# One packed load of columns at the start, and the first work of two mixers moved into the input projection

## What was changed

Three things. First, the vectors, the identity, `iota16` and `strip_sum` arrive as columns in one load of 128 x 688 words (packed when the inputs are laid out), so the 17 loads, the four transposes and the four copies at the start are gone. Second, the exponents, Exp and factors of the first level (m = 64) move from the mixers into tiles 4 and 5 of the input projection. Third, for the first group of stick-breaking heads, PE's scores move behind tile 5 of the projection, and ACT's logs and DVE's losses to the end of the projection's block, ahead of the barrier.

```diff
+    columns_in = sb("columns", [P, COLUMNS])
+    vcol = columns_in[:, 0:4 * P].rearrange("p (g n) -> p g n", g=4)
+    ident = columns_in[:, 4 * P:5 * P]
...
         @block.sync
         def _(sp):
-            def small(dst, src):
-                sp.dma_start(dst, src).then_inc(loaded.sem, 16)
-                loaded.base += 16
-            small(vrows[V_C:V_C + 8, 0, :], a["c"].rearrange("a (r p) -> (a r) p", p=P))
...
-            small(strip_sum[:], a["k_strip_sum"])
+            sp.dma_start(columns_in[:], a["columns"]).then_inc(columns_loaded.sem, 16)
             weights.first_loads(sp)
...
-            pe.wait_ge(loaded.sem, loaded.base)
-            for g, n in enumerate(group_rows):
-                pe.transpose(ps[:, 0, g * P:g * P + n], vrows[0:n, g, :], ident[0:n, 0:n]) \
-                    .then_inc(pe_done.sem, 1)
...
+    def level_exponents(dve, v, m, B, E):
+
+        nb = 1024 // (2 * m)
+        (b_lo, b_hi), (e_lo, e_hi) = level_halves(B, m), level_halves(E, m)
+        mid = b_lo[:, :, m - 1:m].to_broadcast([P, nb, m])
+        v.link(dve.tensor_tensor(e_hi, b_hi, mid, ALU.subtract))
+        dve.tensor_tensor(e_lo, mid, b_lo, ALU.subtract).then_inc(cols_ready.sem, 1)
+
+    def level_factors(dve, v, m, E, q_all, k_all, qe, ke):
+        v.link(dve.tensor_tensor(level_halves(qe, m)[1], level_halves(q_all, m)[1],
+                                 level_halves(E, m)[1], ALU.mult))
+        dve.tensor_tensor(level_halves(ke, m)[0], level_halves(k_all, m)[0],
+                          level_halves(E, m)[0], ALU.mult).then_inc(vec_ready.sem, 1)
...
                         project_features(pe, t, blocks_of(t % 2), hT, arrive=None if t else arrive)
+                    if t == 5:
+
+                        stick.scores(pe, 0)
...
+                    elif t == 4:
+                        act.wait_ge(cols_ready.sem, cols_ready.at(1))
+                        act.activation(E, E, ACT.Exp).then_inc(act_ready.sem, 1)
                     elif t == 5:
...
+                stick.logs(act, 0)
...
-                                    ALU.mult, ALU.add)
+                                    ALU.mult, ALU.add).then_inc(logs_summed.sem, 1)
+                        dve.wait_ge(logs_summed.sem, logs_summed.at(HG_HEADS * TT))
+                        level_exponents(dve, Steps(dve, vec_step), LEVELS[0], B, E)
+                    if t == 5:
+                        dve.wait_ge(act_ready.sem, act_ready.at(1))
+                        level_factors(dve, Steps(dve, vec_step), LEVELS[0], E,
+                                      qa.rearrange("p h t -> p (h t)"),
+                                      km.rearrange("p h t -> p (h t)"), qe, ke)
                     product_wait(dve, t)
...
+                stick.losses(dve, Steps(dve, vec_step), 0)
...
                 mm.then_inc(pe_done.sem, 1)
-                stick.scores(pe, 0)
                 beside.halves(pe, 0, turns[1])
...
-                for n in range(NL + 1):
+                for n in range(1, NL + 1):
...
                 for n, m in enumerate(LEVELS):
...
-                    if n >= 1:
-                        take(n - 1)
+                    if n == 0:
+                        continue
+                    level_exponents(dve, v, m, B, E)
+                    take(n - 1)
                     if n % 2:
-                        stick.losses(dve, v, n // 2)
-                    elif n:
+                        if n > 1:
+                            stick.losses(dve, v, n // 2)
+                    else:
                         stick.keep(dve, v, n // 2 - 1)
```

More of the change, by code:

```diff
@@ L67 @@
 STRIPS = P // STRIP
+V_C, V_C2, V_CCTX, V_BADA = 0, 8, 16, 24
+V_BMOD = 0
+V_LB, V_HGG = 0, 8
+V_NG, V_CW = 16, 112
+V_LNG, V_LNB = 80, 72
+COLUMNS = 5 * P + TOPK + STRIP
 class Signal:
@@ L427, in _build @@
     hT = (hT_hi, hT_lo)
-    ident = sb("ident", [P, P])
+    columns_in = sb("columns", [P, COLUMNS])
+    vcol = columns_in[:, 0:4 * P].rearrange("p (g n) -> p g n", g=4)
+    ident = columns_in[:, 4 * P:5 * P]
+    iota16 = columns_in[:, 5 * P:5 * P + TOPK]
+    strip_sum = columns_in[:, 5 * P + TOPK:COLUMNS]
     tri = sb("tri", [P, P])
@@ L433, in _build @@
     level_mask = sb("level_mask", [P, len(LEVELS) + 1, P], U32)
-    iota16 = sb("iota16", [P, TOPK])
-    vcol = sb("vcol", [P, 4, P])
     cond = sb("cond", [P, KC, STRIP])
-    strip_sum = sb("strip_sum", [P, STRIP])
     adacol = sb("adacol", [P, DEPTH, 48])
@@ L501, in _build @@
     loaded = signal("loaded")
+    columns_loaded = signal("columns_loaded")
     tokens_loaded = signal("tokens_loaded")
@@ L519, in _build @@
     forget_scaled = signal("forget_gates_scaled")
+    logs_summed = signal("forget_logs_summed")
     forget_logged = signal("forget_gates_logged")
@@ L654, in _build @@
     begin_stretch("setup", 1024, 0)
[L655 to L661, removed]
     with nc.Block(no_gpsimd_drain=True) as block:
@@ L689, in _ @@
               .then_inc(tokens_loaded.sem, 16)
-        group_rows = (120, 112, 104, 128)
-        @block.tensor
-        def _(pe):
-            pe.wait_ge(loaded.sem, loaded.base)
-            for g, n in enumerate(group_rows):
-                pe.transpose(ps[:, 0, g * P:g * P + n], vrows[0:n, g, :], ident[0:n, 0:n]) \
-                    .then_inc(pe_done.sem, 1)
         @block.scalar
         def _(act):
+            act.wait_ge(columns_loaded.sem, 16)
             act.wait_ge(vec_ready.sem, vec_ready.at(1))
@@ L712, in _ @@
             v.tick(dve.memset(ones[:], 1.0))
[L713 to L720, removed]
+            dve.memset(cond[:], 0.0).then_inc(vec_ready.sem, 1)
+            dve.wait_ge(columns_loaded.sem, 16)
             v.tick(dve.memset(lbcol[:, 0, 0, :], 0.0))
@@ L733, in _ @@
             dve.memset(stat[:, 5:6], 0.0).then_inc(dots_kept.sem, 1)
-    pe_done.base += 4
     vec_ready.base += 1
@@ L1060, in broadcast_row, with level_halves, input_projection @@
         return mm
-    def input_projection(l, qa, sg, km, ia, ga, qb, kb, vb, B, cleared, beside_columns, entry):
+    def level_halves(ap, m):
+        r = ap.rearrange("p (b two m) -> p b two m", two=2, m=m)
+        return r[:, :, 0, :], r[:, :, 1, :]
+    def level_exponents(dve, v, m, B, E):
[9 more added lines that the diff above has]
+                          level_halves(E, m)[0], ALU.mult).then_inc(vec_ready.sem, 1)
+    def input_projection(l, qa, sg, km, ia, ga, qb, kb, vb, B, E, qe, ke, scores, stick,
+                         beside_columns, entry):
+        cleared = qe, ke, scores
         weights.begin(f"in{l}")
@@ L1140, in _ @@
                                     B[:, b * P:(b + 1) * P], ones[:], sg[:, h, m * P:(m + 1) * P], 0.0,
-                                    ALU.mult, ALU.add)
+                                    ALU.mult, ALU.add).then_inc(logs_summed.sem, 1)
[6 more added lines that the diff above has]
+                                      km.rearrange("p h t -> p (h t)"), qe, ke)
                     product_wait(dve, t)
                     if t == 5:
-                        dve.wait_ge(act_ready.sem, act_ready.at(1))
+                        dve.wait_ge(act_ready.sem, act_ready.at(2))
                         g = ga.rearrange("p t n -> p (t n)")
@@ L1151, in _ @@
                         dve.tensor_copy(dst, ps[:, t % 2, :]).then_inc(unit_free[t % 2].sem, 1)
+                if l == 0:
+                    dve.wait_ge(late_loaded.sem, 16 * 5)
+                stick.losses(dve, Steps(dve, vec_step), 0)
+        logs_summed.base += HG_HEADS * TT
         forget_scaled.base += 1
@@ L1366, in _ @@
                 for n, m in enumerate(LEVELS):
[L1367 to L1377, removed]
-                    if n >= 1:
-                        take(n - 1)
+                    if n == 0:
+                        continue
+                    level_exponents(dve, v, m, B, E)
+                    take(n - 1)
                     if n % 2:
-                        stick.losses(dve, v, n // 2)
-                    elif n:
+                        if n > 1:
+                            stick.losses(dve, v, n // 2)
+                    else:
                         stick.keep(dve, v, n // 2 - 1)
                     dve.wait_ge(act_ready.sem, act_ready.at(1 + n))
[L1387 to L1391, removed]
+                    dve.wait_ge(pe_done.sem, pe_done.at(n + 1))
+                    level_factors(dve, v, m, E, q_all, k_all, qe, ke)
                     dve.wait_ge(vec_ready.sem, vec_ready.at(1 + n))
@@ L3759, in _build @@
         assert beside.tiles == BESIDE_MIXERS[l]
-        input_projection(l, qa, sg, km, ia, ga, qb, kb, vb, rows[:, 0, :], (rows[:, 2, :], ke, scores),
-                         beside.spread, entry)
         oaT, obT = (oa_hi, oa_lo), (ob_hi, ob_lo)
+        Y, L, S = [ap[:, 0:2 * StickBreaking.WIDTH].rearrange("p (n w) -> p n w", n=2)
+                   for ap in (sg.rearrange("p h t -> p (h t)"), y_tok[:, 0, :], y_tok[:, 1, :])]
```

(42 more changed lines are left out.)

## What the kernel has to compute

```python
mod = cond @ w_ada[l] + b_ada[l]
...
hm = x * (1.0 + sc1[:, None]) + sh1[:, None]
proj = hm @ w_in[l]
qa, fa, ia, ga, qb, kb, vb, gate_a, gate_b = jnp.split(proj, IN_SPLITS, axis=-1)
oa = hgrn2_chunkwise(qa..., fa..., ia..., lower_bounds[l])
...
ob = stick_breaking_attention(qb..., kb..., vb...)
```

## Where the time went without the edit

| | |
|---|---|
| time, median of 3 runs | 3511.9 us (3509.25 to 3512.85) |
| profiled execution | 3515.14 us, span 3513.3 us |
| busy share of the span | PE 83%, DVE 67%, ACT 30%, POOL 27% |
| seam between input projection and mixers | layer 0: mixers begin at 126.41 us; layer 1: at 1420.88 us |
| DMA share, 20 to 40 us | 1.02, 421 GB/s |
| DMA share, 120 to 125 and 125 to 130 us | 0.00 and 0.50 |
| DMA share, 135 to 160 us | 0.95 to 1.00 |

### One profiled run, no edit

The page is one execution under the profiler, slowest core; times in us unless marked ns, Lnnn a source line. Parts: engine busy times, 40 slices in busy tenths (PEclk is TensorE's granted clock), DMA queues, the critical chain, the costliest instruction groups (busy, mean ns, idle before and its releaser), DMA issues. The chain is left out here.

```text
span 3513.3 us, 42546 instructions
## 1 busy us (share of the span) xinstructions
PE 2901.6 (83%) x16054; PEld 2238.9 (64%) x16054; DVE 2344.5 (67%) x3769; ACT 1049.8 (30%) x1550; POOL 965.8 (27%) x1028
## 2 busy tenths in 40 slices
PE   7899779945499679799599625777899999999999
PEld 6688368445287328596287212223798898987897
DVE  4657966687877766657966886565555655557654
ACT  3544110010100113543200101121444554546653
POOL 0000054564544570000245567777000000000000
PEclk9999789967799899999699858999999999999999
DMA  7755999999999994746999999999454454553253
GB/s 276 276 214 182 422 396 422 422 402 378 365 408 422 374 404 158 285 150 256 407 407 422 387 399 420 420 402 415 155 186 161 158 187 170 171 176 123 85 184 127
DMA packets 225457, 1034.16 MB, mean 294 GB/s; under 512 B 29256, under 2 KB 32408, under 8 KB 167192
## 3 DMA queue, kind: packets, MB, share of 16 engines
q0 software_dynamic: 147456, 536.94, 38.3%
q1 hardware_dynamic: 77848, 495.17, 37.8%
HBM read 1030.96 MB, written 1.05 MB: 294 GB/s over the span
## 5 line engine op out<-in xcount | busy, mean ns | idle before, releaser
L343 DVE TENSOR_TENSOR w_lo<-raw,w_hi 128x1024 fp32r<-128x1024 f32 (+1 forms) x460 | 551.2, 1205 | 493.9 <-ACT w_hi L330 493.0
L2163 POOL DMA_INDIRECT arena_layer<-in_peer_u,arena_layer x512 | 481.3, 940 | 1219.1 <-DVE arena_layer L2073 752.4
L2229 DVE CUSTOM_DVE_ANT_0 arena_layer<-arena_layer,ps 128x1024 f32<-128x1024 f32 x512 | 606.0, 1219 | 147.9 <-DMA arena_layer<-in_peer_u,arena_layer 123.8
L330 ACT ACTIVATE w_hi<-raw 128x1024 fp32r<-128x1024 f32 (+1 forms) x460 | 478.8, 1044 | 640.1 <-PE ps L772 637.5
L772 PE MATMUL ps<-hT_hi,w_hi 128*128 128x256 f32 x2240 | 636.6, 284 | 15.5 <-DVE hT_lo L977 5.6
L772 PE MATMUL ps<-hT_lo,w_hi 128*128 128x256 f32 x2240 | 635.0, 283 | 0.0
L772 PE MATMUL ps<-hT_hi,w_lo 128*128 128x256 f32 x2240 | 635.0, 283 | 0.0
L2225 DVE SCALAR_TENSOR_TENSOR ps<-arena_layer,ps 128x1024 f32<-128x1024 f32 x344 | 443.4, 1289 | 234.1 <-DMA arena_layer<-in_peer_v,arena_layer 221.9
L2163 POOL DMA_INDIRECT arena_layer<-in_peer_v,arena_layer x512 | 484.4, 946 | 275.1 <-DVE ps L2225 148.7
L772 PEld LDWEIGHTS ps<-hT_hi,w_hi 128*128 128x128 f32 x2240 | 431.2, 193 | 19.2 <-issue 19.2
L772 PEld LDWEIGHTS ps<-hT_lo,w_hi 128*128 128x128 f32 x2240 | 431.3, 193 | 0.0
(11 more groups left out here) (400 smaller groups left out, 3199.9 us busy)
## 6 DMA issues: line engine op xcount, KB each, us to landing
raw<-in_ffn_w_gu SPq DMA_DIRECT2D x122, 1024.0 KB
raw<-in_ffn_w_down SPq DMA_DIRECT2D x54, 1024.0 KB
raw<-in_w_ada SPq DMA_DIRECT2D x48, 1024.0 KB
raw<-in_w_in SPq DMA_DIRECT2D x44, 1024.0 KB
raw<-in_w_mod SPq DMA_DIRECT2D x40, 1024.0 KB
w_whole<-in_w_mod SPq DMA_DIRECT2D x32, 1024.0 KB
w_whole<-in_ffn_w_gu SPq DMA_DIRECT2D x32, 1024.0 KB
raw<-in_conv_w_in SPq DMA_DIRECT2D x18, 1024.0 KB
```

Of the source, the lines that this page charges most:

```text
L330: act.activation(self.hi[:, k, 0:g.chunks(t)[k] * g.cols], self.part(g, t, slot, k // 2, g.starts(t, k), g.starts(t, k + 1)), ACT.Copy).th ...
L343: dve.tensor_tensor(self.lo[:, k, 0:n], self.part(g, t, slot, k // 2, g.starts(t, k), g.starts(t, k + 1)), self.hi[:, k, 0:n].bitcast(F32) ...
L2163: gp.indirect_dma_start(self.grow[:, slot % GR, :], None, self.tables[slot // half_way], bass.IndirectOffsetOnAxis(ap=self.index[:, k:k + ...
L2229: dve.tensor_tensor_reduce(row, row, self.tile, 1.0, 0.0, ALU.mult, ALU.add, cell).then_inc(row_used.sem, 1)
```

## Measured

About level: a run takes 0.18% more time than it did.

The changed kernel takes 3520.6 us (median of 39 runs) against 3515.0 us of the kernel before (39 runs). The ratio is 1.0018, with a 95% interval of 1.0012 to 1.0023: slower by 4.2 to 8.1 us, 6.3 in the middle. The profiled execution has a span of 3518.6 us against 3513.3.

What follows compares the result with a forecast made beforehand. Loads bound the start, and a barrier ACT and DVE reach later bounds each seam. -5.7 us at the start against +4.6 and +3.8 in the layers made 2.7 us slower: 3514.5 us, range 3505 to 3521.

Steps and rivals of the forecast that it cites:

- ACT and DVE set the barrier: Seam to the mixers: ACT and DVE end near 131.4 instead of 126.0, so the barrier opens 5.4 us later per layer.
- the scores lengthen the projection: Input projection: PE's scores of group 0 add about 0.9 us per layer (1.65 at half clock in the mixers).
- what comes back in the mixers: Mixers: only the scores' 1.65 us return, plus about 0.9 us in layer 1; other moved work was mostly hidden already.
- the scores' 1.65 us: Mixers, each layer: PE's time for group 0's scores at half clock, 1.65 us, returns when they move out.
- 0.9 us of waiting for the losses: Mixers, layer 1 only: PE's wait for the losses, about 0.9 us, returns; in layer 0 DMA paces the halves.
- The start: Kernel start: weights load from about 1.5 us instead of 7.19, and the whole lead of about 5.7 us reaches the end.
- a slower kernel by a PE stall at tile 6: Projection: ACT's Exp at tile 4 delays tile 6's splitting, PE waits some 3 us more per layer, 3521 us; slower 0.25.
- The first level's move: Mixers: PE's order hid most of level 0 already, so moving it into the projection returns nothing.

## Looking back

### Why the prediction had the mechanism right and the sum too small

**Main cause.** The kernel is 6.3 us slower (4.2 to 8.1) because ACT's logs and DVE's losses of the first stick-breaking group now stand ahead of the barrier that ends each input projection. PE's last product is long done by then, and it stands idle for 9.17 and 9.10 us in the two layers instead of 3.87. Four kernels show it by the time, in order of that idle time (layer 0; layer 1 differs by at most 0.07 us):

| what stands ahead of the barrier, with the columns packed and the first level moved | PE idle | ratio to before |
|---|---|---|
| scores, logs and losses, the logs behind the last split tile (the whole change) | 9.17 us | 1.0018 (1.0012 to 1.0023) |
| scores, logs and losses, the logs ahead of the last split tile | 6.09 us | 1.0002 (0.9992 to 1.0011) |
| scores alone; logs and losses in the mixers | 3.87 us | 0.9984 (0.9974 to 0.9993) |
| nothing of this group | 3.87 us | 0.9991 (0.9982 to 1.0000) |

Twice 3.08 us of idle time less gave 5.6 us, and twice 5.30 us less gave 12 us with the scores left in the projection and 9.5 us without. Useless work of the same size ahead of the barrier, with nothing moved, made the kernel before 10.2 us slower (6.0 to 14.4). So a late barrier by itself costs about what it adds in idle time, and this outweighs what the packed columns gain.

**Right: ACT and DVE set the barrier.** The prediction said that ACT is free at 123.6 us, that logs with one more table load take 5.9 us and losses 1.8, and that the barrier opens 5.4 us later per layer. In the trace after, the logs run from 117.67 to 123.47 us, 5.8 us, the losses end 2.0 us later, and the idle time of PE grew by 5.30 us in layer 0 and 5.23 in layer 1. The page "ScalarE: Activation LUTs" of the Trainium skill, section "What ACT_TABLE_LOAD costs", gives about 1283 ns for the load, which agrees with the 1.28 us here. It adds about 1380 ns of drain for every switch; here Exp starts at 120.47 us, right behind the load that began at 119.18, and the load 0.02 us behind the operation before it (118.36 + 0.80), so no such drain shows.

**Right: the scores lengthen the projection.** Forecast 0.9 us, measured 1.1: DVE's copies of the first and the last projection tile lie 64.36 us apart with the scores between them, 63.25 without.

**The step that failed: what comes back in the mixers.** The prediction took 4.2 us off again: the scores' 1.65 us in each layer, and 0.9 us of waiting for the losses in layer 1. The times leave room for half of that at most. The changed kernel is 4.2 to 8.1 us slower although its first product starts 6.5 us earlier, so the seams cost 10.7 to 14.6 us. Late barrier and scores make 12.8 us by the traces, so at most 2.1 us came back, and nothing in the middle of the interval. The two moves alone, with the start as before, cost 11.6 us (7.4 to 15.8); against the packed columns alone, which have the same start, the whole change is 1.0018 - 0.9973 = 0.45% slower, 15.8 us.

One trace of each kernel can't size the return, for the mixers take a different time in every trace. From their first product to the first product with the values PE took:

| kernel | layer 0 | layer 1 | less than before, both |
|---|---|---|---|
| before | 21.39 us | 18.99 us | |
| the whole change | 20.14 us | 17.46 us | 2.8 us |
| the moves at the two seams alone | 21.16 us | 17.91 us | 1.3 us |
| the packed columns alone, mixers as before | 21.01 us | 17.64 us | 1.7 us |
| useless work ahead of the barrier, mixers as before | 20.24 us | 17.51 us | 2.6 us |

Kernels from whose mixers nothing was taken show as much "back" as those with the moves. Read about 50 us further, to the first product of the recurrence's outputs, it is 4.7 us for the whole change and 4.4 for the useless work. The rows of before on which this rests:

```profile
131.68 2.20 PE L867 MATMUL ps<-raw,side_layer 128*32 128x512 f32 x16
...
138.16 1.07 PE L867 MATMUL ps<-raw,side_layer 128*32 128x512 f32 x8 [0.45 <-DMA raw<-in_w_ada]
...
144.32 1.06 PE L867 MATMUL ps<-raw,side_layer 128*32 128x512 f32 x8 [0.36 <-DMA raw<-in_w_ada]
146.80 1.06 PE L867 MATMUL ps<-raw,side_layer 128*32 128x512 f32 x8 [1.42 <-DMA raw<-in_w_ada]
147.80 0.66 PE L1200 MATMUL ps<-y_tok,arena_layer 128*64 128x256 f32 x4
...
1420.88 3.75 PE L1287 MATMUL ps<-arena_layer 128*128 128x128 f32 x16 [3.87 <-PEq L1068]
...
1426.07 1.92 PE L867 MATMUL ps<-raw,side_layer 128*32 128x512 f32 x16
...
1439.87 0.66 PE L1200 MATMUL ps<-y_tok,arena_layer 128*64 128x256 f32 x4
```

And the useless work, nothing moved:

```profile
151.49 0.66 PE L1216 MATMUL ps<-y_tok,arena_layer 128*64 128x256 f32 x4
...
1428.32 3.50 PE L1303 MATMUL ps<-arena_layer 128*128 128x128 f32 x16 [9.15 <-PEq L1069]
...
1445.84 0.66 PE L1216 MATMUL ps<-y_tok,arena_layer 128*64 128x256 f32 x4
```

Why so little came back isn't shown by an experiment. Three things in the traces fit:

- The 1.65 us were a price at half clock. The first 5 us of the mixers run at a granted clock of 0.50 to 0.54 in both layers, before and after. With the scores gone, the modulation halves that follow moved into that stretch, and grew: 2.20 us before, 2.37 us after in layer 0; 1.92 and 2.73 in layer 1. Of twice 1.65 us, 2.3 are left. At full clock the scores take 0.92 us, and they make the projection 1.1 us longer: 2.2 us in two layers. Moving them about broke even.
- PE then waited a little more for DMA. Up to the first product with the values in layer 0, the halves waited 0.45, 0.36 and 1.42 us for their weights before, and 1.29 and 1.31 us after: 2.60 instead of 2.23.
- The wait of 0.95 us for the losses in layer 1 is indeed gone, but the last half ahead of the values waits 0.62 us for DMA instead of 0.36.

These are the windows of the two kernels over the first 10 us of the mixers in layer 0 (columns: stretch, us, then PE, PEld, DVE, ACT and POOL busy with counts, granted clock, DMA share, GB/s). Before:

```profile
126.41:131.41 5.00, 5.00 (x24) 4.60 (x24) 3.74 (x6) 2.29 (x2) 0.00 (x0) 0.50 0.80 285
131.41:136.41 5.00, 5.00 (x44) 2.63 (x46) 1.65 (x2) 4.54 (x6) 0.00 (x0) 0.91 0.77 274
```

After:

```profile
125.84:130.84 5.00, 5.00 (x24) 3.84 (x28) 2.59 (x3) 2.30 (x2) 0.00 (x0) 0.54 0.82 283
130.84:135.84 5.00, 4.89 (x44) 2.40 (x36) 1.50 (x3) 0.00 (x0) 0.00 (x0) 1.00 0.99 383
```

The granted clock starts near half in both (0.50 is the 1.2 GHz level), and DMA is at 0.99 in the second stretch after: PE came to the halves sooner than the weights could. ACT has nothing to do there, where it had 4.54 us of work before: the logs were covered by PE's work in the mixers and are covered by nothing at the end of the projection.

**The start: forecast 5.7 us, measured 9.5 (6.3 to 12.7) for the packed columns alone.** The first weight load is issued at 1.21 us instead of 7.19, and PE's first product starts 6.56 us earlier; DVE's copy of the first projection tile comes 6.2 us (columns alone) to 7.0 us (whole change) earlier. So the trace bears out 6 to 7 us, the lower end of the interval. A second small block with a table load and a barrier stands between the columns and the first product in both kernels. The times bear out that the lead was carried to the end.

**The sum.** Forecast: -5.7 + 12.6 - 4.2 = +2.7 us. With 6.5 us for the start (trace) and 2 x (5.3 + 1.1) = 12.8 us for barrier and scores, it is +6.3 us if nothing comes back, which is the middle of the measured 4.2 to 8.1, and +3.5 to +5.0 with the 1.3 to 2.8 us of the traces. The direction was right and the size less than half of it. Of the 6.1 us between the forecast time (3514.5) and the measured one (3520.6), half is the start of the count: the kernel before took 3511.9 us in the three runs that were known and 3515.0 in 39. The alternative of a slower kernel by a PE stall at tile 6, behind ACT's Exp, did not come about: without the scores the projection takes 63.26 us with the level's move and 63.25 without.

**The first level's move.** The prediction put its return at nothing, as the mixers hid level 0 already. It is a cost where the logs stay in the mixers: packed columns with the first level moved and the rest as before took 3510.9 us, 3.7 us more than the packed columns alone. There ACT has to load the table of Exp inside the logs, 1.28 us, and PE's sums wait 0.54 and 1.91 us for the losses in the two layers instead of 0 and 0.95. That is 1.5 us; the rest is open, as the two intervals (0.9982 to 1.0000, 0.9964 to 0.9982) just touch. In the whole change this load is part of the 5.9 us that the prediction gave the logs.

### What to carry to other kernels

Before work is moved "ahead" across a barrier, ask which engine arrives last at that barrier and what covers the work on the other side. Here the work was covered by PE in the mixers and uncovered at the end of the projection, so nearly all of it was added to the span, twice. Count the table loads on both sides of a move as well: an Exp that leaves a stretch can leave its load to the next user there. And price what is taken out of a stretch at half clock by what follows it: the slow stretch stays, and the next work pays part of the price.

### What the runs showed that was not expected

- The granted clock in the first 5 us of the mixers differs between layers and between kernels with the same operations there: in the kernel with the packed columns alone it is 0.50 in layer 0 and 0.66 in layer 1, and the same first 16 products take 3.75 and 2.91 us. A longer idle time ahead made it no worse: with the useless work (9.15 us idle) it is 0.69 in both layers. The page "TensorE: Matmul & The Clock Gate" of the Trainium skill, section "What's actually happening", says that the number of slow matmuls at a start varies for one and the same kernel. The 3.75 and 2.91 us in two layers of one kernel agree with it.

```profile
120.25:125.25 5.00, 5.00 (x24) 4.60 (x24) 3.74 (x6) 2.29 (x2) 0.00 (x0) 0.50 0.79 283
1418.21:1423.21 5.00, 5.00 (x32) 4.09 (x36) 3.74 (x6) 2.77 (x3) 0.00 (x0) 0.66 0.80 277
```

  (Windows of the kernel with the packed columns alone, columns as above.)
- Between the mixers of layer 0 and the first projection copy of layer 1 no operation was changed, and yet the eight profiled executions took from 1149.5 to 1158.2 us for that stretch. A drift of 4 us read there from one pair of traces, as from 0.4 us behind to 2.8 us behind between 1153 and 1241 us in the pair of before and after, says nothing about the change; times of many runs are needed for it.
